# Attention of 32 query blocks in one pipeline with the next head's projection, and an output projection that starts behind one transposed tile

### Which function is being tuned?

```python
def diff_ssd_mixer(h, w_in, q_norm, k_norm, ...):
    proj = h @ w_in
    q, k, v, z, xbc, dt_raw = jnp.split(proj, SPLIT_POINTS, axis=-1)
    q = rmsnorm(q.reshape(b, s, N_DIFF_HEADS, 2, DIFF_QK_DIM), q_norm)
    k = rmsnorm(k.reshape(b, s, N_DIFF_HEADS, 2, DIFF_QK_DIM), k_norm)
    v = v.reshape(b, s, N_DIFF_HEADS, DIFF_V_DIM)
    ...
    attn = diff_attention(q, k, v, lam, subln, lambda_init)
    ssd = ssd_mixer(z, xbc, dt_raw, ...)
    mixed = jnp.concatenate([attn.astype(h.dtype), ssd.astype(h.dtype)], axis=-1)
    return mixed @ w_out

def diff_attention(q, k, v, lam, subln_w, lambda_init):
    ...
    def block(args):                       # one of 8 query blocks of 128 rows
        scores = jnp.einsum('bqhcd,bkhcd->bhcqk', qi, kf) * scale
        ...
        scores = scores - slopes[None, :, None, None, None] * dist
        probs = jax.nn.softmax(scores, axis=-1)
        weights = probs[:, :, 0] - lam * probs[:, :, 1]
        return jnp.einsum('bhqk,bkhd->bqhd', weights, vf)
    ...
    o = rmsnorm(o, subln_w) * (1.0 - lambda_init)
```

### What does the change do?

The loop over heads becomes one sequence of 32 query blocks. After the first head's projection, each of the first 24 query blocks carries beside it one token block of the next head's projection, with its norm and transposes. The key tiles and the probabilities have two sets, the values of a head lie in the slots of the output that its successor will fill, and the weighted difference is written over the first softmax. The transposed weights pass through one bank of PSUM in two halves; the projection uses another bank alone. The splits of the next head's weights move to one place per head, one third on POOL and two thirds on DVE. The loops over heads are written out. In the output projection the weights are loaded into the space of x without waiting, the products start behind the first transposed tile and wait for each weight block by itself, and the other seven transposes stand between the first products; x is loaded after the splits. Some small tables are allocated after these stages. The diff is cut; its parts are, in order, the tiles, the loads, PE, ACT, POOL and DVE of attention, then loads, PE, ACT and DVE of the output projection.

```diff
@@ -811,31 +811,31 @@
 
 def attention(nc, g, hT, low, mixed):
 
-
-
-
-
-
-
     io = g.io
     w_in = io["w_in"][0].rearrange("(p j) n -> p j n", j=KT)
+    UNITS = HEADS * T
+    MERGED = UNITS - T
...
+        raw = sb("w_qkv_raw", [P, 3, KT, P])
+        w_base = nc.sbuf_base
+        w_hi, w_lo = (sbr(f"w_qkv_{n}", [P, KT, 3, P]) for n in ("hi", "lo"))
+        q = sbr("q_hi_over_lo", [P, 2, SEQ])
+        k = sbr("k_hi_lo_twice", [P, 2, 2, 2, SEQ])
+        pr = sb("probs", [P, 2, 2, SEQ])
...
+        v_of = lambda h: o_of(h + 1) if h + 1 < HEADS else raw[:, 2]
+        weights_of = lambda u: pr[:, u % 2, 0, :] if u < MERGED else wt2[:, u % 2, :]
+        weightsT_of = lambda u: wtT if u < MERGED or u % 2 == 0 else wtT2
+        split_in = {T - 1 + T * n: n + 2 for n in range(HEADS - 2)}
...
+                for h in range(HEADS):
+                    if h:
+                        sp.wait_ge(wlr, 3 * h)
                     for n in range(3):
-                        wait(sp, wlr, 3 * h + n)
-                        sp.dma_start(w[:], w_in[:, :, bass.ds(h * P + n * HALF, P)]).then_inc(wl, 16)
-
-                for n in range(3):
-                    sp.dma_start(first_w(n), w_in[:, :, n * HALF:n * HALF + P]).then_inc(wl, 16)
-                with sp.Fori(1, HEADS) as h:
-                    load(h)
+                        sp.dma_start(raw[:, n], w_in[:, :, h * P + n * HALF:h * P + n * HALF + P]).then_inc(wl, 16)
+                    if h == 0:
+                        sp.dma_start(dist[:], io["c_negdist"]).then_inc(dl, 16)
...
+                def project(i):
+                    h = i // T
+                    if i % T == 0:
+                        pe.wait_ge(wlr, 3 * h + 3)
+                    if 4 <= i < T:
+                        pe.wait_ge(nr, i - 3)
+                        pe.wait_ge(vr, i - 3)
+                    if i > T:
+                        pe.wait_ge(nr, i)
+                        pe.wait_ge(vr, i)
...
+                def transpose_qk(i):
+                    pe.wait_ge(nr, i + 1)
+                    wait(pe, tq, i)
+                    wait(pe, tk, i)
+                    for n in range(4):
+                        last = nc.tensor.transpose(g.ps[:, 7, n * P:(n + 1) * P], qk[:, n].rearrange("p r n -> p (r n)"), g.ident[:])
+                    last.then_inc(tr, 1)
...
+                def transpose_weights(u, half):
+                    pe.wait_ge(wr, u + 1)
+                    wait(pe, wte, 2 * u + half)
+                    for n in range(4):
+                        last = nc.tensor.transpose(g.ps[:, 4, n * P:(n + 1) * P], weights_of(u)[:, half * HALF + n * P:half * HALF + (n + 1) * P], g.ident[:])
+                    last.then_inc(wtr, 1)
...
+                for i in range(T + 1):
+                    project(i)
+                    if i >= 1:
+                        transpose_qk(i - 1)
+                for u in range(UNITS + 3):
+                    if MERGED <= u < UNITS:
+                        scores(u)
+                    if u >= 3:
+                        weigh_values(u - 3)
+                    if 2 <= u < UNITS + 2:
+                        transpose_weights(u - 2, 0)
+                    if u < MERGED:
+                        scores(u)
+                    if 2 <= u < UNITS + 2:
+                        transpose_weights(u - 2, 1)
+                    if u < MERGED:
+                        transpose_qk(u + T)
+                    if u + 1 < MERGED:
+                        project(u + T + 1)
...
+                def copy_weightsT(u, half):
+                    act.wait_ge(wtr, 2 * u + half + 1)
+                    wait(act, pv, u if u <= MERGED else u - 1)
+                    nc.scalar.activation(weightsT_of(u)[:, half * HALF:(half + 1) * HALF], g.ps[:, 4, :], ACT.Copy).then_inc(wte, 1)
...
+                split_w(0)
+                for i in range(T):
+                    squares_and_values(i)
+                    if i == 3:
+                        act.wait_ge(wl, 96)
+                        for n in range(3):
+                            nc.scalar.activation(w_hi[:, :, n, :], raw[:, n], ACT.Copy).then_inc(whr, 1)
+                    high_parts(i)
+                for u in range(UNITS + 3):
+                    if u < MERGED:
+                        squares_and_values(u + T)
+                    if u in split_in:
+                        split_w(split_in[u])
+                    if 2 <= u < UNITS + 2:
+                        copy_weightsT(u - 2, 0)
+                    if u >= 3:
+                        outputs(u - 3)
+                    if 2 <= u < UNITS + 2:
+                        copy_weightsT(u - 2, 1)
+                    if u < UNITS:
+                        exps(u, 1)
+                    if u < MERGED:
+                        high_parts(u + T)
+                    if u < UNITS:
+                        exps(u, 0)
...
+                split_w(0)
+                for i in range(T):
+                    rstd(i)
+                    if i == 3:
+                        split_w(1)
+                for u in range(UNITS):
+                    if u < MERGED:
+                        rstd(u + T)
+                    if u in split_in:
+                        split_w(split_in[u])
+                    if u >= T + 3 and (u - 3) % T == 0:
+                        o_rstd((u - 3) // T - 1)
+                o_rstd(HEADS - 1)
...
+                def split_w(h):
+                    for n in (1, 2):
+                        dve.wait_ge(whr, 3 * h + n + 1)
+                        tt(V, wlo_of(h)[:, :, n, :], raw[:, n], whi_of(h)[:, :, n, :].bitcast(F32), ALU.subtract).then_inc(wlr, 1)
...
+                def neg_scores(u, c):
+                    h, t = u // T, u % T
+                    if u >= 2:
+                        dve.wait_ge(wr, u - 1)
+                    if c == 0 and 2 <= u < MERGED + 2:
+                        dve.wait_ge(wtr, 2 * (u - 1))
+                    dve.wait_ge(sr, 2 * u + 2 - c)
...
+                split_w(0)
+                for i in range(T):
+                    sums(i)
+                    normed(i)
+                    if i == 3:
+                        split_w(1)
+                        dve.wait_ge(dl, 16)
+                    low_parts(i)
+                for u in range(UNITS + 1):
+                    if u < MERGED:
+                        sums(u + T)
+                    if u < MERGED:
+                        normed(u + T)
+                    if u in split_in:
+                        split_w(split_in[u])
+                    if u < UNITS:
+                        neg_scores(u, 1)
+                        neg_scores(u, 0)
+                    if u >= 1:
+                        weights(u - 1)
+                    if u < MERGED:
+                        low_parts(u + T)
+                    if u >= T + 4 and (u - 4) % T == 0:
+                        normed_o((u - 4) // T - 1)
+                normed_o(HEADS - 1)
...
@@ -1092,7 +1142,7 @@
 
     io = g.io
     with ExitStack() as ctx:
-        w = ctx.enter_context(nc.sbuf_tensor("w_out_raw", [P, 2, D], F32))
+        w = g.x
...
             def _(sp):
                 for j in range(KT):
-                    wait(sp, wlr, j - 1)
-                    sp.dma_start(w[:, j % 2, :], wv[:, j, :]).then_inc(wl[j], 16)
+                    sp.dma_start(w[:, j, :], wv[:, j, :]).then_inc(wl[j], 16)
                 for t in range(T):
+
+                    sp.wait_ge(wlr, t + 1)
                     sp.dma_start(g.x[:, t, :], io["x"][t * P:(t + 1) * P, :]).then_inc(xl, 16)
...
-                for t in range(4):
-                    transposes(t)
+                transposes(0)
                 for t in range(T):
-                    if t < 4:
-                        transposes(4 + t)
                     pe.wait_ge(ml, t + 1 if t < 4 else T)
-                    pe.wait_ge(wlr, KT)
                     wait(pe, xa, t - 1)
                     for half in range(2):
                         n = slice(half * HALF, (half + 1) * HALF)
                         for j in range(KT):
+                            if t == 0 and half == 0:
+                                pe.wait_ge(wlr, j + 1)
                             for m, (a, b) in enumerate(((srcT, w_hi), (srcT, w_lo), (low, w_hi))):
                                 last = nc.tensor.matmul(g.ps[:, 4 + 2 * (t % 2) + half, :], a[:, j, t * P:(t + 1) * P], b[:, j, n],
                                                         start=j == 0 and m == 0, stop=j == KT - 1 and m == 2)
+                        if t < 4:
+                            if 2 * t + half + 1 < T:
+                                transposes(2 * t + half + 1)
...
-                    if t < 4:
-                        for j in (2 * t, 2 * t + 1):
+                    if t == 0:
+                        for j in range(KT):
                             act.wait_ge(wl[j], 16)
```

(150 more changed lines are left out.)

124 lines of the change are left out of this document (30 added, 94 removed).

### Where does the old version spend its time?

How to read it: one execution, slowest core, us unless ns; L and a number is a source line. 1 busy time by engine, 2 the same in 40 slices (tenths; PEclk the granted TensorE clock), 3 DMA queues, 4 the chain that set the end, 5 groups by cost and what they waited for, 6 DMA issues and landing times. The chain is left out here.

```text
span 1822.3 us, 21913 instructions
## 1 busy us (share of the span) xinstructions
PE 1525.2 (84%) x7021; PEld 1143.2 (63%) x7021; DVE 1035.8 (57%) x1538; ACT 778.6 (43%) x1311; POOL 366.7 (20%) x420
## 2 busy tenths in 40 slices
PE   6997985797979877977699999983995499999981
PEld 5795655686868665864477676751573376767660
DVE  4541882655555563135377767656435677777754
ACT  4235752454545363023455555531103255555540
POOL 2000001121211100010134344321002133434330
PEclk9998987899989997998799999995998599999995
DMA  5100002000000014055689999958205379999967
GB/s 189 48 1 1 1 1 68 13 24 12 24 0 23 1 36 150 0 200 213 235 319 362 360 354 363 355 206 335 98 5 218 134 299 357 369 353 360 356 232 282
DMA packets 87611, 316.87 MB, mean 174 GB/s; under 512 B 23105, under 2 KB 41195, under 8 KB 60408
## 3 DMA queue, kind: packets, MB, share of 16 engines
q1 hardware_dynamic: 64793, 265.65, 38.5%
q0 software_dynamic: 19296, 33.60, 4.9%
q10 hardware_dynamic: 3456, 16.78, 2.3%
HBM read 298.13 MB, written 54.53 MB: 194 GB/s over the span
## 5 line engine op out<-in xcount | busy, mean ns | idle before, releaser
L88 DVE TENSOR_TENSOR w_lo_e<-w_raw,w_hi_e 128x2048 fp32r<-128x2048 f32 x128 | 292.6, 2295 | 100.2 <-ACT w_hi_e L1638 99.9
L1638 ACT ACTIVATE w_hi_e<-w_raw 128x2048 fp32r<-128x2048 f32 x124 | 237.1, 1923 | 53.2 <-DMA w_raw<-in_expert_w 52.4
L1601 PE MATMUL ps<-w,hiddenT_e 128*128 128x512 f32 x512 | 233.6, 599 | 8.4 <-DVE hiddenT_e L1685 8.4
L1621 PE MATMUL ps<-w_hi_e,xT_hi_e 128*128 128x512 f32 x512 | 206.8, 404 | 0.0
L1621 PE MATMUL ps<-w_hi_e,xT_lo_e 128*128 128x512 f32 x512 | 200.8, 392 | 0.0
L1621 PE MATMUL ps<-w_lo_e,xT_hi_e 128*128 128x512 f32 x512 | 200.3, 391 | 0.0
L1601 PEld LDWEIGHTS ps<-w,hiddenT_e 128*128 128x128 f32 x512 | 98.1, 192 | 107.5 <-issue 102.7
L1546 POOL DMA_INDIRECT y_rows<-y_block_e,scatter_rows x64 | 64.9, 1013 | 354.5 <-DVE y_block_e L1690 321.6
L88 DVE TENSOR_TENSOR xT_lo_e<-ps,xT_hi_e 128x512 fp32r<-128x512 f32 x132 | 85.0, 686 | 86.0 <-ACT xT_hi_e L1644 86.0
L1649 ACT ACTIVATE y_block_e<-ps 128x512 f32<-128x512 f32 x64 | 38.2, 597 | 195.1 <-PE ps L1601 195.1
L885 PE MATMUL ps<-w_qkv_hi,hT_mix_hi 128*128 128x384 f32 x256 | 90.0, 351 | 25.8 <-DVE w_qkv_lo L88 24.4
(11 more groups left out here) (322 smaller groups left out, 2954.3 us busy)
## 6 DMA issues: line engine op xcount, KB each, us to landing
w_raw<-in_expert_w SPq DMA_DIRECT2D x128, 1024.0 KB, 13.3
w<-in_expert_w SPq DMA_DIRECT2D x64, 1024.0 KB, 8.8
h_rows<-h_ffn SPq DMA_DIRECT2D x16, 512.0 KB, 15.2
y_by_token_mix<-y_rows SPq DMA_DIRECT2D x8, 1024.0 KB, 12.4
w_fourier_dft<-fourier_rows SPq DMA_DIRECT2D x4, 2048.0 KB, 23.8
y_by_token<-y_rows ACTq DMA_DIRECT2D x8, 1024.0 KB, 10.2
w_ssd_raw<-in_w_in SPq DMA_DIRECT2D x5, 1024.0 KB, 5.6
w_qkv_raw<-in_w_in SPq DMA_DIRECT2D x9, 512.0 KB, 3.9
```

The costliest lines, as they stand in the source:

```text
L88: return e.tensor_tensor(out=out, in0=a, in1=b, op=op)
L1601: last = nc.tensor.matmul(g.ps[:, 5 + half, :], hT[:, j, :], w2s[:, s, j, half * HALF:(half + 1) * HALF], start=j == 0, stop=j == 1)
L1621: last = nc.tensor.matmul(g.ps[:, s, :], a[:, s, j, :], b[s][:, :, j, :], start=j == 0 and n == 0, stop=j == KT - 1 and n == 2)
L1638: nc.scalar.activation(wh[s][:, n, :, :], raw[:, s, n, :, :], ACT.Copy).then_inc(whr, 1)
```

### How long did it take before?

| | |
|---|---|
| median of 3 runs | 1829.66 us (1826.4 to 1830.19) |
| profiled execution | 1824.1 us |
| its span | 1822.3 us |
| PE busy | 1525.2 us (84%) |
| DVE busy | 1035.8 us (57%) |
| ACT busy | 778.6 us (43%) |
| POOL busy | 366.7 us (20%) |
| first and last product of the head projections start at | 294.0 and 615.6 us |

### Faster or slower?

The edit saved 3.1% of the run time.

The kernel after takes 1772.7 us (median of 4 runs, 1770.9 to 1774.6) against 1829.9 us before (also 4 runs, one more than in the table above): a ratio of 0.9691, 95% interval 0.9673 to 0.9709, so 57 us faster.

The account below looks back on a forecast made before the run. The norm's chain in the engines' fixed order was taken to set each merged step at 9.0 us, above PE's 8.0. About 60 us from three heads and about 10 from the output projection gave 1760 us, between 1742 and 1784.

Parts of the forecast that it names:

- a head takes 72 us instead of 95: Attention, projection beside query blocks: at 9.0 us a merged step, a head takes 72 us instead of 95.
- a merged step has 8.0 us of PE's work: Attention, PE in one merged step: 4.7 us of projection plus 3.3 us of query block, 8.0 us.
- the norm's chain: Merged step: next block's projection waits for squares, sums, POOL's 1.0 us power and norm, in fixed order; 9.0 us estimated.
- 24 instructions for a query block's share: PE in a merged step: a query block's 24 instructions, at 72 per 10 us, take 3.3 us.
- the weight splits and a longer last head take 9 of 69 us: Attention: with first projection, splits and a last head using one bank in two halves, about 60 us gained, not 69.
- a split costs some 3 us: Attention's merged steps: weight splits stand in the way, some 3 us each time.
- the output projection saves about 10 us: Output projection: starting behind one tile and per weight block saves about 10 us, transposes among the products paid for.
- 60 us from attention's heads: Attention: about 60 us come out of three heads, after first projection, weight splits and longer last head.

### Why the forecast held its direction and range, and where it was off

- **The main cause.** Attention's gain is the overlap of one head's query blocks with the next head's projection. With each head's projection put back ahead of its query blocks, and with it the order and most buffers of before, the kernel took 1831.9 us against 1772.7 us: the overlap, with the buffers arranged for it, is worth 59 us. PE does the same products in both; in attention (392.0 us against 335.5) it sat idle for 65 us there and for 27 here, and was busy for 327 us there and for 308 here, at a mean granted clock of 0.94 and 0.97. So two thirds of the gain are gaps that PE no longer has, and one third is products that take less time; part of that is the clock, which was at its lower level behind such gaps (0.53 in one stretch of 10 us of the kernel before). With the output projection of before put back alone the kernel took 1787.5 us, so that part is worth 14.8 us. The two are more than the 57 us of the whole, because the rest of the rewrite of attention costs some 17 us where nothing overlaps; 2.6 us of that are left in the first head of the kernel after (six distances between token blocks, 0.44 us each).
- **The forecast that a head takes 72 us instead of 95.** Right. The three heads took 281.8 us between the squares of their last blocks and take 221.6: 73.9 us a head against 93.9, with two of the weight splits included.
- **The forecast that a merged step has 8.0 us of PE's work and that the norm's chain sets its length, at 9.0 us.** The number was near by luck, and the reason wrong. A merged step takes 9.20 us, and PE is busy in all of it. The forecast counted 24 instructions for a query block's share; each of its 8 value products, in plain float32, is recorded as two, so it is 32, and 32/72 x 10 = 4.4 us. With the 4.7 us of a token block that makes 9.1. The chain was taken to be the limit with no wait that showed it, and the two errors met at 9. A second power of 1.0 us on POOL in every merged norm left 16 of the 24 steps at 9.20 us: the chain has slack there.
- **The forecast that the weight splits and a longer last head take 9 of 69 us.** This is the step that moved the time off the forecast, a mis-sized term of the sum. From the last squares to the last value product the kernel took 50.9 us before and takes 67.6, so the last head alone gives back 16.7 us. About 7 us are PE work of the head before it, the value products of three blocks at 1.78 us and the transposes of two at 0.88, which now run behind the last projection. Another 4.4 us are the single bank for the transposed weights: PE waits 0.78 us in each block for the copy of the first half, and a block takes 5.47 us. With a second bank for the last head alone five blocks took 4.50 us, and the stretch fell by those 4.4 us. About 4 us more lie in the last three blocks, whose value products follow after 4.48, 4.58 and 4.58 us, against 4.38, 2.66 and 2.50 before; with the second bank they are little better (4.24, 4.35, 4.35), and no run shows what would shorten them. The first head costs 4.8 us more: the 2.6 us above, and 3 us for a weight split in its middle, less 0.8 us at its start.
- **The forecast that a split costs some 3 us.** Right: around them two steps took 13.03 and 11.54 us instead of 9.20. PE is idle for 1.9 us both times; behind the first the granted clock of the next 10 us fell to 0.84, behind the second it stayed at 1.00, and that goes with the other 1.5 us. In the kernel with the second bank, which leaves these steps as they are, both took 13.06 us. The Trainium skill, page "TensorE: Matmul & The Clock Gate", section "What's actually happening", says that the clock has a half rate, which is given when the engine has been idle, and that its checks run free of the program; two equal gaps with unequal clocks agree with that.
- **The forecast that the output projection saves about 10 us.** Right in its mechanism and small: 14.6 us in the trace, 14.8 by undoing it. The first product starts 20 us sooner behind the last value product, and the transposes of four more tiles between the products, with short waits for weight blocks, give 6 us back.
- **The sum.** Forecast were 60 us from attention's heads and 10 from the output projection, 1760 us. Measured in the trace are 40.6 us up to the last value product, the earlier start of 1.9 included, and 14.6 behind. The measured 1772.7 us lie in the range of 1742 to 1784. The two ends of the pipeline cost 21.5 us and the two splits between them 6, where 9 were set aside for all of it; the output projection gave 4.6 us more than forecast.

### What carries over to other kernels?

When two phases with different full engines are laid side by side, the merged step can't be shorter than the sum of the shared engine's time per block in each phase. Here PE's two shares of a merged step are 4.69 us for the token block and 4.51 for the query block, and the step is their sum, 9.20 us. The distances between repeats of before, 4.88 and 4.50 us, add up to 9.4, a little too much. Idle time that goes can be worth more than itself: behind the gaps PE's clock was at its lower level too. Price the ends by themselves: what of the last overlapped block runs behind it, and what the buffers that were halved to make room cost where there is nothing left to overlap. An undo experiment needs its own schedule tuned as well: with the scores placed last in a block and the buffers of the kernel after, the kernel with the overlap undone took 1877.8 us, 46 us more than with the order and buffers of before.

### What did the runs show of the hardware?

- A float32 product with 128 columns appears in the trace as two matmuls: 256 value products are recorded as x512, and the 8 of a block take 1.78 us, 0.22 each. The transposes of the same width appear once each and take 0.10 to 0.11 us (8 in 0.79 to 0.88). The Trainium skill, page "FP8 and Floating Point Precision", section "TensorE Precision Notes", counts four passes through the array for true float32; an estimate by that page, four times 128 columns at the 2.4 GHz of this stretch, is 0.21 us, and the trace agrees for the value products. The transposes here take half of that.
- DVE's subtraction that splits a weight tile takes 1.21 us at the least and up to 2.74 us in the kernel after, where POOL subtracts its own third beside it (2.4 us); in the kernel with the overlap undone, where DVE's share for the later heads came after POOL's, all six of those took 1.22 or 1.23 us. The row of the kernel after, by tile:

```profile
L88 DVE TENSOR_TENSOR w_qkv_lo<-w_qkv_raw,w_qkv_hi x8: 1210/1868/2740, 288.4 to 489.9; 128x1024 fp32r<-128x1024 f32 x8
```

At a later head DVE's two subtractions take 2.74 and 1.21 us, 3.95 us together. By an estimate, all three on DVE alone, at the 1.22 us that each took for the first head of the kernel before, would be 3.7 us. So sharing the split with POOL gained nothing here.
